# A two-layer mixture-of-experts encoder on one core: release-ordered ring buffers, a reordered routing chain, column blocks at a layer's end, rounds of any four experts, and sinks as a softmax column

## What was changed

- The buffers are used in the order 0 1 2 3 4 9 5 6 7 8, and the attention part raises `freed_attn` at five points in place of four.
- A layer's last round computes the down projection in five column blocks (256, 256; 256, 128, 128). The second unit is loaded as three pieces and the first as two. Products, copies and scatters alternate.
- A round may hold any four experts. Layer 1 has one wide round (experts 1, 7, 28, 30) in place of three.
- h of the feed-forward norm is turned earlier, both sums of squares are taken on ScalarE, the routing chain has group and expert logits in one tile and masks with `off`, ranks come from three products, and the softmax weights are computed on POOL and applied (`weigh_experts`) after the first `pick`.
- A sink logit is a 257th column of the masked map, so that the exponential's sum has it already; the maxima of two differential maps are taken one after the other; some projections move to other steps.
- After layer 1 the sum stays in PSUM: squares and gains are taken from there by halves, and the result is stored in four pieces.

```diff
-QUAD = (2, 0, 3, 1, 4, 7, 5, 6)
-WIDE = ((), (0, 1, 7))
-NBIN = 4 + NE + 2
+ROUNDS = (
+    tuple(tuple(range(4 * q, 4 * q + 4)) for q in (2, 0, 3, 1, 4, 7, 5, 6)),
+    ((8, 9, 10, 11), (1, 7, 28, 30), (12, 13, 14, 15), (3, 4, 5, 6), (16, 17, 18, 19), (0, 2, 29, 31), (20, 21, 22, 23), (24, 25, 26, 27)))
+WIDE = ((), (1,))
+NBIN = NE + 2
...
-BUF = [n % NBUF for n in range(NUNIT)]
+BUF = [(0, 1, 2, 3, 4, 9, 5, 6, 7, 8)[n % NBUF] for n in range(NUNIT)]
+BLOCKS = ((0, 0, 256), (0, 256, 512), (1, 0, 256), (1, 256, 384), (1, 384, 512))
+BLOCK_BANKS = (4, 5, 6, 7, 4)
...
+            def block_load(l, m):
+
+                half, a, b = BLOCKS[m]
+                n = NUNIT - 2 + half
+                sp.dma_start(ring[:, BUF[n] * UNIT + 8 * a:BUF[n] * UNIT + 8 * b], w_units[l * NIT + NIT - 1, 4 + half, :, 8 * a:8 * b]).then_inc(
+                    landed_block[m] if a else landed[BUF[n]], 16)
+
...
-                        sp.wait_ge(s["freed_attn"], 4 * l + (1, 1, 1, 1, 1, 2, 3, 3, 4, 3)[BUF[n]])
+                        sp.wait_ge(s["freed_attn"], 5 * l + (1, 1, 1, 1, 1, 2, 3, 4, 5, 2)[BUF[n]])
...
-                    if j == 3 and k == 0:
+                    if (j, k) in ((2, 2), (3, 3)):
                         mm.then_inc(s["freed_attn"], 1)
                     if k == KD - 1:
                         mm.then_inc(s["wout_ps"], 1)
 
-                FILL = {3: (0, 1), 4: (1, 2), 5: (2, 3), 6: (3, 5), 7: (5, 6), 8: (6, 8)}
+                FILL = {3: (0, 2), 4: (2, 3), 5: (3, 4), 6: (4, 6), 7: (6, 8)}
+
+                OUT_STEPS = (12, 13, 16, 17, 18, 19)
...
-                    if 0 <= t_ - NPLAIN < NPLAIN // 2:
-                        project(0, t_ - NPLAIN)
+                    if t_ in OUT_STEPS:
+                        project(0, OUT_STEPS.index(t_))
...
                 for j in range(4):
-                    if j == 3:
-                        turn_h(l, 1, 0)
                     for k in range(NPLAIN // 2, KD):
                         project(j, k)
-
-                for tt in range(TT):
-                    if tt == 1:
-                        turn_h(l, 1, 1)
+                        if (j, k) == (2, NPLAIN // 2):
+                            turn_h(l, 1, 0)
+
+                def logits(tt):
+
                     for k in range(KD):
                         if k % 4 == 0:
                             pe.wait_ge(s["hT_sb"], 8 * l + 5 + 2 * tt + k // 4)
-                        mm = pe.matmul(ps[:, 4, tt * 64:tt * 64 + G + NE], hT[:, k, tt * P:(tt + 1) * P], w_r[:, l, k, :],
+                        mm = pe.matmul(ps[:, 4, tt * 64:tt * 64 + NR], hT[:, k, tt * P:(tt + 1) * P], w_r[:, l, k, :],
                                        start=(k == 0), stop=(k == KD - 1))
-                        if tt == 0 and k == 0:
-                            mm.then_inc(s["freed_attn"], 1)
                     if tt == 1:
                         mm.then_inc(s["logit_ps"], 1)
-                    if tt == 0:
-                        start_from_x(0, 0)
-                        start_from_x(0, 1)
-                start_from_x(1, 0).then_inc(s["freed_attn"], 1)
+
+                pe.wait_ge(s["hT_sb"], 8 * l + 5)
+                start_from_x(0, 0).then_inc(s["freed_attn"], 1)
+                turn_h(l, 1, 1)
+                logits(0)
+                logits(1)
+                start_from_x(0, 1).then_inc(s["freed_attn"], 1)
+                start_from_x(1, 0)
+                start_from_x(1, 1)
 
                 pe.wait_ge(s["member_ready"], l + 1)
-                pe.matmul(ps[:, 5, 0:NBIN], tri, member[:, 0, :], start=True, stop=True)
-                pe.matmul(ps[:, 5, 64:64 + NBIN], ones, member[:, 0, :], start=True, stop=False)
-                pe.matmul(ps[:, 5, 64:64 + NBIN], tri, member[:, 1, :], start=False, stop=True)
-                pe.matmul(ps[:, 5, 128:128 + NBIN], ones, member[:, 0, :], start=True, stop=False)
-                pe.matmul(ps[:, 5, 128:128 + NBIN], ones, member[:, 1, :], start=False, stop=True).then_inc(s["rank_ps"], 1)
-                start_from_x(1, 1)
+                pe.matmul(ps[:, 5, 2 * NBIN:3 * NBIN], ones, member[:, 1, :], start=True, stop=False, skip_group_check=True)
+                pe.matmul(ps[:, 5, 0:2 * NBIN], tri, member[:, :, :], start=False, stop=False, skip_group_check=True)
+                pe.matmul(ps[:, 5, NBIN:3 * NBIN], ones, member[:, 0:1, :].broadcast_to([P, 2, NBIN]),
+                          start=False, stop=True, skip_group_check=True).then_inc(s["rank_ps"], 1)
                 gather(before * NIT + l, 0, 0)
                 gather(before * NIT + l, 0, 1)
...
+                    def down_block(m):
+
+                        half, a, b = BLOCKS[m]
+                        n = NUNIT - 2 + half
+                        w = ring[:, BUF[n] * UNIT + 8 * a:BUF[n] * UNIT + 8 * b].rearrange("p (e c n) -> p e c n", e=4, c=2)
+                        if a:
+                            pe.wait_ge(landed_block[m], 16 * done + 16)
+                        else:
+                            unit_in(n)
+                        for c in range(2):
+                            for j in range(4):
+                                r0 = 32 * ORDER[j]
+                                mm = pe.matmul(ps[r0:r0 + 32, BLOCK_BANKS[m], a:b], hidT[0][:, c, r0:r0 + 32],
+                                               w[:, j, c, :], start=(c == 0), stop=(c == 1), skip_group_check=True)
+                                if m == 2 and c == j == 0:
+                                    mm.then_inc(s["freed"], 1)
+                        mm.then_inc(s["y_ps" if b == 512 else "yb_ps"], 1)
+
+                    def scatter_block(u, m):
+
+                        half, a, b = BLOCKS[m]
+                        if m == 0:
+                            pe.wait_ge(s["yb_dve"], done + 1)
+                        elif m == 1:
+                            pe.wait_ge(s["y_dve"], u + 1)
+                        elif m < 4:
+                            pe.wait_ge(s["yb_act"], 2 * done + m - 1)
+                        else:
+                            pe.wait_ge(s["y_act"], u + 1)
+                        for tt in range(TT):
+                            mm = pe.matmul(ps[:, 2 * tt + half, a:b], pickT[(NIT - 1) % 2][:, tt * P:(tt + 1) * P], y_sb[:, half, a:b],
+                                           start=False, stop=False, skip_group_check=True)
+                            if tt == 0 and m == 4:
+                                mm.then_inc(s["freed"], 1)
...
+                        if i == NIT - 1:
+                            pe.wait_ge(s["hidTa_sb"], u + 1)
+                            down_block(0)
+                            down_block(1)
+                            pe.wait_ge(s["pickT_sb"], u + 1)
+                            for m in range(2, 5):
+                                scatter_block(u, m - 2)
+                                down_block(m)
+                            scatter_block(u, 3)
+                            scatter_block(u, 4)
+                            continue
                         for half in range(2):
                             unit_in(6 * i + 4 + half)
...
-                            i = act.activation(prob[t_ % 4][:, qt, :], src, ACT.Exp, bias=nmax[:, t_, qt:qt + 1],
-                                               accum_out=psum_[:, t_, qt:qt + 1])
+                            if kind == "swa":
+                                i = act.activation(prob[t_ % 4][:, qt, :], masked[t_ % 2][:, qt, :], ACT.Exp, bias=nmax[:, t_, qt:qt + 1],
+                                                   scale=-1.0, accum_out=psum_[:, t_, qt:qt + 1])
+                            else:
...
+                for tt in range(TT):
+                    act.wait_ge(s["x_mixed"], 4 * l + 2 * tt + 2)
+                    square_rows(tt)
+                    act.drain()
 
+            for half in range(2):
+                act.wait_ge(s["acc1_ready" if half else "acc0_ready"], act.snap(passes) * NIT)
+                for tt in range(TT):
+                    if tt == 1:
+                        act.wait_ge(s["fin_gain"], 2 * half + 1)
+                    act.activation(junk, ps[:, 2 * tt + half, :], ACT.Square, accum_out=fssq[:, half, tt:tt + 1]).then_inc(s["fin_sq"], 1)
+                    act.drain()
+            act.wait_ge(s["fin_gain"], 4)
+            for tt in range(TT):
+                act.wait_ge(s["fin_rms"], tt + 1)
+                act.activation(hTf[:, tt * D + 512:tt * D + D], x[:, tt, 512:D], ACT.Copy, scale=rs[:, tt:tt + 1]).then_inc(s["out_act"], 1)
...
+                    if r >= 10:
+
+                        for m in range(MLA_H + 3 * (r - 10), MLA_H + 3 * (r - 9)):
+                            n = MAPS[m][5]
+                            pool.wait_ge(s["prob_ready"], NMAPS * l + m - 1)
+                            pool.tensor_copy(masked[m % 2][:, :, T:TS], nsink[:, l, n:n + 1].unsqueeze(1).broadcast_to([P, TT, 1])).then_inc(
```

(139 more changed lines are left out.)

270 lines of the change are left out of this document (126 added, 144 removed).

## What the kernel has to compute

```python
for l in range(2):
    h = rms_norm(x, attn_norm[l])
    (mq, mkv, mkr, sq, sk, sv, dq, dk, dv) = split(h @ w_in[l])          # 1024 -> 2080
    o_mla  = mla_mixer(mq, mkv, mkr, ...)      # 6 heads, low-rank q and kv, 256 x 256 maps
    o_swa  = swa_mixer(sq, sk, sv, sink, ...)  # 6 heads, |i-j| <= 128, softmax over keys + one sink logit
    o_diff = diff_mixer(dq, dk, dv, ...)       # 4 heads, softmax map 0 - lambda * softmax map 1, then a norm
    x = x + concat(o_mla, o_swa, o_diff) @ w_out[l]
    t = rms_norm(x, ffn_norm[l])
    g_idx = argmax(t @ w_rg + b_rg)            # 1 of 4 groups
    e_in  = (t @ w_re + b_re)[group g_idx]     # 8 logits
    top_val, top_idx = top_k(e_in, 2)
    top_w = softmax(top_val) * g_gate
    y = sum over experts e of (silu(t @ w_gate[e]) * (t @ w_up[e]) * comb[e]) @ w_down[e]   # F = 256
    x = x + y
out = rms_norm(x, final_norm)
```

## Where the time went without the edit

| what | value |
|---|---|
| time, median of 3 (lowest to highest) | 744.83 us (744.15 to 745.65) |
| the profiled execution: its time, its span | 743.16 us, 741.4 us |
| TensorE busy | 652.0 us (88%) |
| VectorE, ScalarE, GpSimd busy | 203.9, 130.8, 34.8 us |
| DMA, mean over the span | 316 GB/s, 234.57 MB |
| expert units | 96 of 2048 KB, 26.0 us from issue to landing |
| in the chain that ended last | TensorE 68%, DMA 22%, VectorE 5% |

### Profiler output for the unedited kernel

How to read it: one execution, slowest core, us unless ns; L and a number is a source line. 1 busy time by engine, 2 the same in 40 slices (tenths; PEclk the granted TensorE clock), 3 DMA queues, 4 the chain that set the end, 5 groups by cost and what they waited for, 6 DMA issues and landing times.

```text
span 741.4 us, 9437 instructions
## 1 busy us (share of the span) xinstructions
PE 652.0 (88%) x3622; PEld 344.4 (46%) x3622; DVE 203.9 (27%) x671; ACT 130.8 (18%) x375; POOL 34.8 (5%) x79
## 2 busy tenths in 40 slices
PE   6999988979999857867799998899799999999873
PEld 4566645456444322423255665455554443444321
DVE  2042674262111110100120447733511111102113
ACT  1023573002000000000102245710110001001001
POOL 1040000000000000000001300000000000000001
PEclk9999998989999998999999999999799999999998
DMA  9930058387999999999994000945899999999992
GB/s 372 427 128 1 0 206 362 113 331 322 430 427 428 428 427 429 427 426 429 423 428 189 1 1 0 390 190 208 348 400 428 429 428 427 425 428 428 426 429 118
DMA packets 18047, 234.57 MB, mean 316 GB/s; under 512 B 2000, under 2 KB 2128, under 8 KB 2768
## 3 DMA queue, kind: packets, MB, share of 16 engines
q1 hardware_dynamic: 17856, 233.87, 75.1%
q10 hardware_dynamic: 144, 0.07, 0.0%
HBM read 232.89 MB, written 1.05 MB: 316 GB/s over the span
## 4 chain that ended last, share of the span: by engine, by line
PE 68%; DMA 22%; DVE 5%; issue 1%; ACT 1%; POOLq 1%; DVEq 1%; SPq 0%; ACTq 0%
DMA ring<-expert_units_dram 21%; PE banks L584 15%; PE banks L807 12%; PE banks L663 8%; PE banks L821 7%; PE banks L551 6%; PE banks L834 6%; PE banks L678 2%; PE banks L614 2%; PE banks L709 2%; PE banks L621 1%; PE banks L737 1%; PE banks L541 1%; PE banks L744 1%; PE banks L571 1%
## 5 line engine op out<-in xcount | busy, mean ns | idle before, releaser
L807 PE MATMUL banks<-ring,shared 128*32 128x512 f32 (+1 forms) x1024 | 143.2, 623 | 24.7 <-DMA ring<-expert_units_dram 24.2
L584 PE MATMUL banks<-ring 128*128 128x384 f32 (+2 forms) x320 | 115.7, 514 | 2.1 <-DVE ring L1095 2.1
L807 PEld LDWEIGHTS banks<-ring,shared 128*32 128x32 f32 (+1 forms) x1024 | 38.6, 117 | 115.7 <-issue 74.5
L821 PE MATMUL banks<-ring,shared 128*32 128x512 f32 (+1 forms) x512 | 71.3, 607 | 20.1 <-DMA ring<-expert_units_dram 12.4
L584 PEld LDWEIGHTS banks<-ring 128*128 128x128 f32 x320 | 59.6, 190 | 46.7 <-issue 23.8
L1396 DVE SCALAR_TENSOR_TENSOR shared<-shared,cc,banks 128x256 f32<-128x256 f32 x19 | 9.1, 481 | 165.6 <-ACT shared L986 165.6
L663 PE MATMUL banks<-ring,shared 128*128 128x512 f32 x96 | 47.3, 636 | 0.4 <-ACT ring L947 0.4
L821 PEld LDWEIGHTS banks<-ring,shared 128*32 128x32 f32 (+1 forms) x512 | 19.3, 115 | 60.4 <-issue 35.1
L551 PEld LDWEIGHTS banks<-shared,x 128*128 128x128 f32 x320 | 40.5, 202 | 13.1 <-issue 11.5
L986 ACT ACTIVATE shared<-banks,slot_rs 128x256 f32<-128x256 f32 x19 | 9.0, 474 | 192.2 <-PE banks L807 192.1
L1356 DVE TENSOR_TENSOR shared<-banks,cst 128x512 f32<-128x512 f32 x36 | 24.9, 692 | 62.7 <-PE banks L551 62.3
(11 more groups left out here) (187 smaller groups left out, 609.6 us busy)
## 6 DMA issues: line engine op xcount, KB each, us to landing
ring<-expert_units_dram SPq DMA_DIRECT2D x96, 2048.0 KB, 26.0
ring<-in_w_in_dram SPq DMA_DIRECT2D x16, 1040.0 KB, 25.0
ring<-in_w_out_dram SPq DMA_DIRECT2D x4, 2048.0 KB, 31.4
ring<-in_w_up_dram SPq DMA_DIRECT2D x2, 1632.0 KB, 30.0
cst<-const_dram SPq DMA_DIRECT2D x1, 1116.5 KB, 22.7
x<-in_x_dram SPq DMA_DIRECT2D x2, 512.0 KB, 4.3
out_dram<-ring SPq DMA_DIRECT2D x2, 512.0 KB, 2.7
g_fin<-in_final_norm_dram SPq DMA_DIRECT2D x1, 512.0 KB, 33.9
```

The source lines that it names most:

```text
L584: mm = pe.matmul(ps[:, bank, 0:w], hT[:, k, tt * P:(tt + 1) * P], win[:, k, c0:c0 + w], start=(k == 0), stop=(k == KD - 1))
L807: mm = pe.matmul(ps[r0:r0 + w, gu_bank(l, i, j // 2), :].rearrange("p (w f) -> p w f", w=2), hTg[i % 2][:, k, r0:r0 + w], unit_gu(n)[:, k ...
L821: mm = pe.matmul(ps[r0:r0 + w, 4 + half, :], hidT[which][:, c, r0:r0 + w], unit_down(6 * i + 4 + half)[:, 2 * which + j, c, :], start=(whi ...
```

## Forecast, written ahead of the run

The prediction took the kernel to be bound by the weight stream where the change acts. Savings of 9.2 (routing), 2 (attention), 6 (layer ends) and 3.5 (final norm) sum to 20.7 us, giving 724 us, range 718 to 731.

## Measured

Run time went down by 3.2%.

On the chip the changed kernel took 721.07 us (median of 4, 718.51 to 724.4), the kernel before, run beside it, 745.24 us. The ratio is 0.9677, interval 0.9647 to 0.9706: 24.2 us faster, inside the range of 718 to 731 us. The profiled execution, the shortest of its four, took 718.51 us, with a span of 716.7 us.

What follows compares the result with a forecast made beforehand.

Steps and rivals of the forecast that it cites:

- central mechanism: Both layers: a layer's end moves with the start of gate_up in its first expert round, as the weight stream binds.
- ahead of the first rounds: Start of each layer up to gate_up of its first expert round: 5.6 us saved per layer, 11.2 in all.
- behind them: From gate_up of the first expert round onward: 3 us saved in layer 0 and 6.5 in layer 1.
- Attention: Attention in both layers: sinks as a column and paired maxima remove short VectorE work, 1 us per layer, 2 in all.
- Routing: Between attention and the first expert round: earlier logits, shorter VectorE chain and fewer rank products save 4.6 us per layer.
- The earlier logits: Before routing: turning h earlier and squaring on ScalarE let logits be read at about 518 instead of 520.20, about 2 us.
- The VectorE chain: Routing on VectorE, per layer: the chain falls from 5.0 us to 3.3, so 1.7 us off.
- The ranks: Routing, per layer: rank products fall from five to three, 0.9 us off.
- A layer's end: Last down projection of each layer: a last block of 128 columns shortens work after the load, 3 us per layer.
- The norm itself: Final norm after layer 1: squares and gains by halves from the banks cut 9.5 us to about 6, 3.5 off.
- Buffer order and wide rounds: Expert rounds: fewer wide rounds buy nothing; the new ring order is needed for an earlier start but worth nothing alone.
- second pass: Rounds without 64-slot pairs: an expert over 32 tokens restreams 48 units, 235 us, about 959 us; chance of slower 0.05.

## Looking back

### Why the prediction was right, and where its terms were off

The forecast of 724 us held at 721.07 us, and so did its central mechanism, that the time moves with the start of the first expert round. Its terms did not, and two errors cancelled: ahead of the first rounds 11.2 us was forecast and 23.7 measured, behind them 9.5 forecast and 1.1 measured. With only the first error mended the forecast would have been about 712 us, with only the second about 733, both outside the range. That the number came out is in part luck.

**Main cause.** Gate_up of the first expert round starts 11.8 us (layer 0) and 11.9 us (layer 1) earlier, 23.7 of the 24.7 us between the two spans. From gate_up of layer 1 to the end the kernel before took 206.4 us and the changed one 206.2. In six further kernels, each with one part put back or added, that start in layer 1 lay anywhere from 510.6 to 535.3 us and the rest of the run between 204.3 and 207.5 us. That is what the forecast said of the weight stream: 38 of a layer's 48 units can be requested only after round 0 has begun to free the ring of ten, and then they come at some 428 GB/s in all eight kernels. The Trainium skill ("DMA: Bandwidth & Descriptors", section "Where 436 GB/s comes from") gives 435 GB/s as the ceiling of the path into SBUF; the trace, with 416 to 433 in its full slices, stays just below it and so agrees.

**Attention: forecast 1 us per layer, measured 5.4.** This step failed. I held that TensorE was mostly busy there, so that short VectorE work hardly counted. With the whole attention stage put back, the changed kernel took 731.44 us, 10.4 more. With only sinks and paired maxima put back it took 725.0, 3.9 more, at the edge of the scatter: some 2 us per layer where 1 was forecast. The rest comes with the steps at which projections and copies are slotted in, which I had priced at nothing and which weren't put back without the softmax part. An idle of 2.06 us on TensorE came shortly before eight projections that took 5.40 us in place of 3.60. So it was in all three kernels with the old steps (in layer 1, idles of 2.06 or 2.07 us, then 5.40, 5.40 and 5.08), and in all five with the new ones the idle was 0.34 or 0.35 us and the eight took 3.60 to 3.70. Elsewhere an idle of that length did not always bring half clock: in the last round but one of the changed kernel 16 products took 1.92 us behind 2.98 us of waiting and the next 16 took 3.57 behind 2.96. The Trainium skill ("TensorE: Matmul & The Clock Gate", section "Part 1: The HAM clock gate") says that the throttled state is the default and activity releases it, with 1.2 and 2.4 GHz the two states. The granted clocks of 0.50 (694 to 698 us) and 1.00 agree with these states. That activity keeps the clock up does not show everywhere: with the routing gap filled in the kernel before, the gather behind it ran at 0.70 in layer 1.

**Routing: forecast 4.6 us per layer, measured 6.6.** The earlier logits gave 2.4 us (2 forecast). The VectorE chain fell from 5.0 to 4.0 us, so 1.0 and not 1.7; the wide one-hots (0.36 us) and the maxima for pairs (0.23) may have taken some of it back, which no run tested. The ranks gave 1.5 (0.9 forecast). The gather and what stands behind it, of which I had nothing, gave 1.7 us. Of this, 1.1 is that 32 gather products ran in 3.84 us at full clock where they had taken 4.90 in a stretch at a mean of 0.67; the other 0.7 is that a product of x of 2.05 us no longer stands between ranks and gather. TensorE had idled for 5 us ahead of that stretch, but the idle is not shown to be the cause of the clock: with this gap filled in the kernel before, ranks and gather of layer 0 ran at 1.00, but the gather of layer 1 took 5.40 us, and the time did not fall (744.55 us against 745.21). The changed kernel with the old attention stage still took 13.8 us less than the kernel before, against 2 x 6.6 = 13.2 read from the traces. That agrees only roughly, as the 13.8 also hold the final norm and the blocks. No part of routing was put back by itself, so its parts are sizes read from the two traces.

**A layer's end: forecast 3 us in layer 0 and 6.5 in layer 1 with the final norm, measured 0.9 and 0.2.** This is the step that failed most. I priced the cutting of the last down projection into column blocks as if the last load were what TensorE waits for. When that projection begins, at 700.74 us, the loads are all but done (73 GB/s from 700 to 708 us, so some 0.6 MB), and TensorE is at work for nearly all of the next 8.4 us. In the kernel before, the same products and scatters took 9.4 us, with two waits for copies of 0.90 and 0.70 us and none to speak of for the last load (it landed as TensorE came free), so of these 9.4 us blocks could save at most 1.6. Without the blocks the kernel took 719.0 us, no slower. In layer 0 they saved 1.4 us; in layer 1 the saving was hidden by 1.7 us of half clock in the last gate products. From the start of these products to the end of the last scatter it is 14.4 us before and without the blocks, and 15.1 in the changed kernel; it was 13.1 in the kernel with blocks and three wide rounds, whose gate products ran at full clock. And the last gate unit came 1.1 us later after gate_up than before (183.6 against 182.5 us). The norm itself gave 2.0 us and not 3.5: 9.55 us from the last scatter to the end before, 7.6 after; it was not put back alone.

**Buffer order and wide rounds: forecast to buy nothing by themselves.** With three wide rounds back in layer 1 the kernel took 722.18 us and with the old buffer order 722.92, neither apart from 721.07 beyond the intervals. But the forecast also called the new order needed for the earlier start; that part is not borne out, as with the old order gate_up of layer 1 started at 510.63 us against 510.46. No second pass occurred: 96 units' worth of weights were loaded, as before.

### What to carry to other kernels

Where a ring of buffers is refilled at the memory's rate, find the one event that frees its first buffer and price a change by how far it moves that event, each layer anew. Price idle gaps of TensorE at more than their length, since the work behind them can run at half clock, but don't count on a filler in one gap. Before cutting the last transfer into pieces, check whether the last product waits for it at all.

### What the runs showed that was not expected

The same kernel's time varies with where slow spells fall. Four executions of the changed kernel took 718.51, 719.25, 722.89 and 724.40 us with mean granted clocks of 0.970, 0.968, 0.958 and 0.954. The same gather of 32 products took 3.84, 4.90, 5.40, 5.48 or 6.57 us in different stretches and kernels, although the work ahead of it was the same in several of them (3.84 in the changed kernel, 6.57 with the wide rounds put back, both with 1.0 us of idle ahead). A difference of 2 us between two such kernels can't be given to the edit without several executions and a trace of each.

In the last round of the changed kernel the clock was 0.50 from 690 to 698 us, just when the last gate unit had landed. With three wide rounds, which leave TensorE less idle, the same 16 products ran at full clock in 1.92 us, but so they did without the blocks, where TensorE idles about as long. What decides is open.
